# A gated-delta-rule stage: one fp32 product with a tile of ones becomes two fp32r products of exact parts

### What is the reference?

```python
beta = jax.nn.sigmoid(b.astype(jnp.float32))
g = -jnp.exp(a_log.astype(jnp.float32)) * jax.nn.softplus(a.astype(jnp.float32) + dt_bias)
...
g = jnp.cumsum(chunks(g), axis=-1)
tri_incl = jnp.tril(jnp.ones((CHUNK, CHUNK), bool))
tri_strict = jnp.tril(jnp.ones((CHUNK, CHUNK), bool), -1)
decay = jnp.exp(jnp.where(tri_incl, g[..., :, None] - g[..., None, :], -jnp.inf))
lower = jnp.where(tri_strict, jnp.einsum('nbhid,nbhjd->nbhij', k_beta, k) * decay, 0.0)
...
attn = jnp.where(tri_incl, jnp.einsum('nbhid,nbhjd->nbhij', q, k) * decay, 0.0)
```

### What was edited?

The gates of each block of four tiles are split on VectorE into an fp32r part (`gate_hi`) and the rest (`gate_lo`). GpSimd multiplies the mask of zeros and ones by each part, into two tiles of fp32r. TensorE multiplies an fp32r tile of ones by both, into the same accumulation. VectorE copies the tile of ones once, early in the stage.

```diff
@@ -196,7 +196,9 @@
         ident_b = s.sb("ident_b", [HEADS * NB, BASE, BASE])
         eps_l2 = s.sb("eps_l2", [P, 1])
         half_pi, freq = s.sb("half_pi", [P, 1]), s.sb("freq", [P, 1])
-        cums = s.sb("cums", [P, HEADS, P])
+        cums_hi, cums_lo = s.sb("cums_hi", [P, HEADS, P], F32R), s.sb("cums_lo", [P, HEADS, P], F32R)
+        ones_r = s.sb("ones_r", [P, P], F32R)
+        gate_hi, gate_lo = s.sb("gate_hi", [P, TILES, HEADS], F32R), s.sb("gate_lo", [P, TILES, HEADS], F32R)
         eg_last = s.sb("eg_last", [P, 4, HEADS, 2])
         sq = s.sb("sq", [P, HEADS, P])
         ssq = s.sb("ssq", [P, 2 * HEADS])
@@ -244,7 +246,7 @@
         lat_stored = [s.sem(f"lat_stored{n}") for n in range(2)]
         pos_loaded, angle, abs_done, packed_done = (s.sem(n) for n in ("pos_loaded", "angle", "abs_done", "packed_done"))
         rate_done, pre = s.sem("rate_done"), s.sem("pre")
-        cums_done = s.sem("cums_done")
+        cums_done, gate_split, ones_made = s.sem("cums_done"), s.sem("gate_split"), s.sem("ones_made")
         k_turned, q_turned, turned_done = s.sem("k_turned"), s.sem("q_turned"), s.sem("turned_done")
         eg_done, qeg_done, dif_done, dec_done = s.sem("eg_done"), s.sem("qeg_done"), s.sem("dif_done"), s.sem("dec_done")
         ssq_done, log_done, root_done, newton = (s.sem(n) for n in ("ssq_done", "log_done", "root_done", "newton"))
@@ -525,7 +527,9 @@
 
                 reached(pool, turned_done, m)
                 pool.wait_ge(pre, PRE * (m // PER_BLOCK + 1))
-                pool.tensor_tensor(cums[:], each(upto[:]), heads(of(m, GATE)), ALU.mult).then_inc(cums_done, 1)
+                pool.wait_ge(gate_split, 2 * (m // PER_BLOCK + 1))
+                pool.tensor_tensor(cums_hi[:], each(upto[:]), heads(gate_hi[:, m].bitcast(F32)), ALU.mult).then_inc(cums_done, 1)
+                pool.tensor_tensor(cums_lo[:], each(upto[:]), heads(gate_lo[:, m].bitcast(F32)), ALU.mult).then_inc(cums_done, 1)
 
             def decayed(m):
                 if own(m):
@@ -615,8 +619,11 @@
                     pe.transpose(b2[:, h], value(m, h), ident[:])
                 reached(pe, L_done, m)
                 reached(pe, attn_done, own_of(m))
-                pe.wait_ge(cums_done, m + 1)
-                pe.matmul(flat(b3), ones[:], cums[:].rearrange("p h f -> p (h f)"), start=True, stop=True).then_inc(turned_done, 1)
+                pe.wait_ge(cums_done, 2 * (m + 1))
+                if m == 0:
+                    pe.wait_ge(ones_made, 1)
+                pe.matmul(flat(b3), ones_r[:], cums_lo[:].rearrange("p h f -> p (h f)"), start=True, stop=False)
+                pe.matmul(flat(b3), ones_r[:], cums_hi[:].rearrange("p h f -> p (h f)"), start=False, stop=True).then_inc(turned_done, 1)
 
             def p_gram_k(m):
 
@@ -1058,7 +1065,11 @@
                     dve.tensor_scalar(ba[:, :, 0:HEADS], ba[:, :, 0:HEADS], 1.0, None, ALU.add).then_inc(pre, 1)
                     dve.wait_ge(pre, n + 10)
                     dve.reciprocal(column(turn, BETA), ba[:, :, 0:HEADS]).then_inc(pre, 1)
+                    tiles = slice(PER_BLOCK * turn, PER_BLOCK * (turn + 1))
+                    dve.tensor_copy(gate_hi[:, tiles], soft[:, 2]).then_inc(gate_split, 1)
                     dve.tensor_copy(column(turn, GATE), soft[:, 2]).then_inc(pre, 1)
+                    dve.wait_ge(gate_split, 2 * turn + 1)
+                    dve.tensor_tensor(gate_lo[:, tiles], soft[:, 2], gate_hi[:, tiles].bitcast(F32), ALU.subtract).then_inc(gate_split, 1)
                 if add is not None:
                     n, w = PRE * add, PER_BLOCK * HEADS
                     view = lambda k: flat(b1)[:, w * k:w * (k + 1)].rearrange("p (t h) -> p t h", h=HEADS)
@@ -1193,6 +1204,8 @@
 
             x_low(0, 0)
             w_low(0)
+            dve.wait_ge(const_sem, 3)
+            dve.tensor_copy(ones_r[:], ones[:]).then_inc(ones_made, 1)
             for k in range(1, KD):
                 x_low(0, k)
             w_low(1)
```

### Where does the old version spend its time?

One profiled execution on the slowest core, in us unless ns is written; L12 is line 12 of the kernel. 1 busy time (PEld: TensorE's weight loads), 2 busy tenths in 40 slices (PEclk: granted clock), 3 DMA queues, 4 the chain that ended last, 5 costly groups with the idle time before them and its releaser, 6 DMA issues. The chain is left out here.

```text
span 1099.9 us, 15648 instructions; the slowest of 8 cores (1087.1 to 1099.9 us)
## 1 busy us (share of the span) xinstructions
PE 942.6 (86%) x5658; PEld 808.5 (74%) x5658; DVE 647.5 (59%) x1155; ACT 504.5 (46%) x1109; POOL 273.3 (25%) x575
## 2 busy tenths in 40 slices
PE   5997788999999999889983656799978799999977
PEld 4786577787787878778972434688867699998855
DVE  3783665667775777576744775344435655554473
ACT  3574544655665544565334534223333344444342
POOL 4800554345333545445500321000000000000001
PEclk9998998999999999999996767899998799999989
DMA  6445122421232211212005313000008255566621
GB/s 170 136 119 160 55 74 65 155 72 53 71 95 77 85 57 57 86 53 82 20 4 160 112 29 135 1 1 1 1 5 311 93 178 188 176 189 187 194 79 38
DMA packets 53804, 105.12 MB, mean 96 GB/s; under 512 B 22492, under 2 KB 23772, under 8 KB 53472
## 3 DMA queue, kind: packets, MB, share of 16 engines
q1 hardware_dynamic: 53728, 104.13, 31.2%
HBM read 94.28 MB, written 9.83 MB: 95 GB/s over the span
## 5 line engine op out<-in xcount | busy, mean ns | idle before, releaser
L562 PE MATMUL pre_h<-pre_x_hi,pre_w_lo 128*128 128x512 f32 (+1 forms) x440 | 187.0, 425 | 21.8 <-DVE pre_w_lo L1014 10.7
L564 PE MATMUL pre_h<-pre_x_hi,pre_w_hi 128*128 128x512 f32 (+1 forms) x440 | 165.7, 377 | 0.0
L563 PE MATMUL pre_h<-pre_x_lo,pre_w_hi 128*128 128x512 f32 (+1 forms) x440 | 165.2, 375 | 0.0
L2201 DVE TENSOR_TENSOR tail_w_lo<-early_w_raw,tail_w_hi 128x1024 fp32r<-128x1024 f32 x84 | 102.5, 1225 | 89.3 <-ACT tail_w_hi L2138 89.2
L2138 ACT ACTIVATE tail_w_hi<-early_w_raw 128x1024 fp32r<-128x1024 f32 x84 | 88.4, 1057 | 94.3 <-PE tail_high_ps L2081 45.8
L562 PEld LDWEIGHTS pre_h<-pre_x_hi,pre_w_lo 128*128 128x128 f32 x440 | 85.0, 193 | 43.6 <-issue 12.3
L1014 DVE TENSOR_TENSOR pre_w_lo<-pre_w_raw,pre_w_hi 128x1024 fp32r<-128x1024 f32 x55 | 70.8, 1289 | 62.6 <-ACT pre_w_hi L790 62.4
L2108 PE MATMUL tail_low_ps<-tail_xT_hi,tail_w_lo 128*128 128x256 f32 x352 | 100.6, 286 | 2.4 <-issue 2.4
L2109 PE MATMUL tail_low_ps<-tail_xT_lo,tail_w_hi 128*128 128x256 f32 x352 | 100.5, 285 | 0.0
L2110 PE MATMUL tail_low_ps<-tail_xT_hi,tail_w_hi 128*128 128x256 f32 x352 | 100.4, 285 | 0.0
L564 PEld LDWEIGHTS pre_h<-pre_x_hi,pre_w_hi 128*128 128x128 f32 x440 | 84.4, 192 | 15.6
(11 more groups left out here) (335 smaller groups left out, 2197.4 us busy)
## 6 DMA issues: line engine op xcount, KB each, us to landing
early_w_raw<-w_tail SPq DMA_DIRECT2D x84, 512.0 KB, 4.0
pre_w_raw<-w_in SPq DMA_DIRECT2D x55, 512.0 KB, 4.0
pre_x_raw<-xT SPq DMA_DIRECT2D x32, 256.0 KB, 5.9
scratch_blocks_L<-pre_L SPq DMA_DIRECT2D x12, 256.0 KB, 2.1
scratch_hT<-pre_lat_out SPq DMA_DIRECT2D x8, 256.0 KB, 4.0
lat_kv<-scratch_hT SPq DMA_DIRECT2D x4, 512.0 KB, 6.0
tail_affine<-affine SPq DMA_DIRECT2D x1, 2048.0 KB, 13.4
lat_w_raw<-w_uq SPq DMA_DIRECT2D x3, 512.0 KB, 5.7
```

The lines of the kernel that those rows point to most:

```text
L562: pe.matmul(acc, w_lo[:, slot, ws], x_hi[:, k, cols], start=(k == 0), stop=False)
L563: pe.matmul(acc, w_hi[:, slot, ws], x_lo[:, k, cols], start=False, stop=False)
L564: op = pe.matmul(acc, w_hi[:, slot, ws], x_hi[:, k, cols], start=False, stop=(k == KD - 1))
L2201: dve.tensor_tensor(w_lo[:, u % RING], w_raw[:, u % RAW], w_hi[:, u % RING].bitcast(F32), ALU.subtract).then_inc(w_lo_done, 1)
```

### What were the times without the change?

| | before |
|---|---|
| time, median of 3 (range) | 1099.75 us (1097.95 to 1100.85) |
| profiled execution: span of the slowest core | 1099.9 us |
| spans of the 8 cores | 1087.1 to 1099.9 us |
| PE busy, share of the span | 942.6 us, 86% |
| DVE busy | 647.5 us, 59% |
| ACT busy | 504.5 us, 46% |
| POOL busy | 273.3 us, 25% |
| the fp32 product, PE records | 32 of 594 ns (two for each product) |
| `cums` on POOL | 16 of 1.03 to 1.49 us |

### What did the forecast say?

TensorE was taken to set the pace in the first stage's sixteen steps (busy 96.4 of 100 us). 4.8 us gained less 1.5 lost gave 3.3 saved: 1096.4 us, range 1093.2 to 1100.3.

### Did it help?

The edit cost 0.95% of the run time.

The changed kernel takes 1109.50 us (median), the kernel before 1099.75: 1.0095 times as long, 95% interval 1.0077 to 1.0114. It is slower by about 10 us, where 3.3 us less had been forecast.

What follows compares the result with a forecast made beforehand.

Steps and rivals of the forecast that it cites:

- The size of the product: First stage, TensorE's queue: fp32 product holds about 0.86 us, two fp32r products 0.46; 0.40 us saved a step.
- three quarters of 6.4 us: First stage's sixteen steps: of 6.4 us saved on TensorE, 4.8 us lands, since most remaining waits move with TensorE.
- 1 us for VectorE beside GpSimd: First stage: GpSimd's second masked tile slows VectorE operations beside it, in few steps; 1 us lost.
- strongest way to the other side: Second masked tile meets a convolution in most steps, VectorE loses 12.8 us, 8.5 shows; about 1102; slower had chance 0.11.
- The split of the gates: On VectorE, two added 128x16 operations for each of four blocks, with a semaphore hop; under 0.5 us in all.

### Why was the prediction wrong?

The change replaced one fp32 product in each of sixteen steps by two fp32r products of split parts, and had GpSimd write two masked tiles a step for them in place of one. A gain of 3.3 us was forecast; the kernel became 9.75 us slower (1109.50 against 1099.75, 1.0095 times).

**The main cause is GpSimd's second masked tile.** With nothing but such a second tile added to the kernel before, into a tile that nobody reads, it took 1107.34 us against 1100.25 (1.0069, 1.0044 to 1.0095). With the fp32r products but only one masked tile it took 1102.69 (1.0024, 1.0001 to 1.0046). 0.69% and 0.24% make 0.93%, where 0.95% was measured. That they add up so well is in part chance, as they do not do it step by step. In the profiled executions (mean of four cores) steps 6 and 10 of the sixteen (numbered from 0) are together 3.1 us longer in the changed kernel, and 2.9 with the second tile alone: these are the tile's. Steps 5 and 9 are together 2.9 us longer too; there the second tile alone adds nothing, and the fp32r products with one tile make it 4.2. What lengthens those is that the products are done earlier, as told below.

**The size of the product was right.** The fp32 product was put at 0.86 us and the pair at 0.46, 0.40 saved. The trace has 0.39 from the transposes ahead of it to the second projection product behind it, and with one masked tile the steps in which TensorE's waits stay at 0.6 us fell from 29.18 to 28.78 us.

**The step that failed first: that three quarters of 6.4 us would land,** because TensorE was busy for 96 of 100 us and its waits would move with it. A busy share of 96% over several steps hides that they have different limits. Of the eight steps in the middle of the stage half end on TensorE, and with one masked tile those gave 0.4 to 0.5 us each. In the other half TensorE waits for VectorE's parts of the solve, the tiles `Z` and `U`, which stand behind a convolution or the gates on VectorE's queue; there an earlier TensorE only waits longer. That was seen with GpSimd's mask of the decays held back in these steps until `Z` or `U` was written, so that it could not meet the convolution there: with the fp32r products (and one tile) they took the same time as with the fp32 product, and TensorE's waits in each were 0.3 to 0.4 us longer. As a whole these two kernels took 1093.0 and 1092.8 us (mean of four cores). And the earlier sums had a price: ScalarE's decays and GpSimd's mask came 0.4 us earlier beside the convolution. In one step the mask started 1.27 us behind the convolution's start in place of 1.66, ran ahead of its last part instead of behind it, and TensorE's wait went from 0.54 to 1.83 us.

**The second that failed: 1 us for VectorE beside GpSimd.** The forecast had seen three convolution operations take 3.88 us for 2.33 beside GpSimd's wide work. It held that for rare, put 1 us for it, and gave a slower kernel a chance of 0.11; a second tile that meets the convolution in most steps was its strongest way to the other side, 8.5 us lost and a time of 1102. The second tile alone costs about 7 us, and not by way of the convolution: between the first and the last product the convolution operations took 65.9 us with it and 65.7 without (mean of eight cores). It holds up what stands behind them on VectorE's queue: the first operation of the gates took 1.01 us for 0.16 in steps 6 and 10, a weight split 1.78 for 1.23 in step 4, and TensorE's waits behind them grew by about 0.85 and 0.55 us. So the 8.5 us came near the 7 by luck. What is delayed is small: VectorE's busy time on the slowest core grew by 11.6 us in 648, of which the new operations themselves are about half. But it lies on the way to `Z` and `U`: TensorE's waits between the first and the last of these products grew from 34.7 to 44.9 us (mean of eight cores). And behind longer waits the granted clock falls to the lower level: after one of 3.83 us (1.70 before) it was 0.57 to 0.58 for 4 us, and eight products took 2.08 us for 1.16. Counted as length times what the clock lacked of full, waits included, this makes up to 12.8 us over the stage, against 7.9 before. The forecast had no term for the clock.

The Trainium skill says of this, on the page "SBUF — State Buffer", section "SBUF: two separate sides", that VectorE (with two SBUF inputs) and GpSimd share a port pair which is an exclusive lock, held for the whole instruction, and that the loser fully blocks. The trace agrees: the convolution, which reads two SBUF tiles, took 5.38 us beside three wide GpSimd operations of 3.3 us together, 3.05 more than alone, and GpSimd's mask took 1.79 us for 1.26 where the convolution was first. With the second tile alone VectorE's operations that read a PSUM bank kept their times (`Z` 22.6 us in all, 22.7 before; the updates of `U` 21.7 in both).

**The split of the gates** was put at under 0.5 us. Alone it left the kernel at 1099.11 us against 1100.25 (1.0010, 0.9985 to 1.0034): right, nothing that can be told.

The earlier mask has a part in step 12 too, where it was not held back in the kernels of 1093.0 and 1092.8 us. With the fp32r products it starts 0.3 us earlier, meets two operations of the convolution in place of one, and TensorE's wait for `Z` grows from 3.1 to 4.3 us; the step is 1.3 us longer, nearly as much as the four steps that end on TensorE had given together (1.4).

What stays open: the rest of step 12, which took 18.51 us in the kernel before and 19.86 with nothing but the gates split, at the same wait of 3.1 us, and what the change does to the first four steps and the last two, where single profiled executions of like kernels differ by 1 us and more. No run isolates these.

### What carries over to other kernels?

Ask of each step which wait ends last, before multiplying a saving by the number of steps: an engine at 96% still had half of its steps in the middle of the stage paced by another, and a saving there only lengthens a wait, or moves a third engine's work into a worse place. An elementwise operation on GpSimd is not free because GpSimd is idle three quarters of the time: it is paid by VectorE's operations on SBUF tiles beside it, even one of 128x16, at the place where something waits for them. A longer wait of TensorE costs more than its length when the clock falls behind it, as it did here behind 3.83 us.

### What did the hardware show unexpectedly?

Who is held up between VectorE and GpSimd turns on less than 0.1 us. In steps 5 and 9 of the kernel before, GpSimd's mask of the decays started 0.03 to 0.04 us behind the last operation of the convolution in four of sixteen cases (eight cores, two steps), took its 1.27 us, and that operation took 1.85 us for 0.75; in eleven it started 0.07 to 0.17 us behind, the operation took 0.75 and the mask 1.71 to 1.82. In step 5 of the changed kernel's slowest core the mask won, GpSimd's three operations went through in a row (1.26, 1.03 and 1.03 us, no longer than alone) and the convolution took 5.38 us. Five steps later the convolution had started 0.21 us ahead of the mask, and both sides took turns:

```profile
408.60 3.87 DVE L1038 SCALAR_TENSOR_TENSOR pre_conv<-pre_h_pad,pre_taps,pre_conv 128x512 f32<-128x512 f32 x3
408.81 1.67 POOL L358 TENSOR_TENSOR pre_dec<-pre_dif,pre_below 128x512 f32<-128x512 f32 x1 [8.09 <-ACT pre_dif L913]
...
410.44 1.48 POOL L531 TENSOR_TENSOR pre_cums_hi<-pre_upto,pre_gate_hi 128x512 fp32r<-128x512 f32 x1
411.88 1.48 POOL L532 TENSOR_TENSOR pre_cums_lo<-pre_upto,pre_gate_lo 128x512 fp32r<-128x512 f32 x1
412.39 1.01 DVE L1059 TENSOR_TENSOR pre_soft<-pre_ba,pre_bias 128x16 f32<-128x16 f32 x1
```

Here GpSimd's operations are stretched (1.48 us for 1.03) and the convolution takes 3.87 us. A VectorE operation on 128x16 then waits for the last of them, 1.01 us for 0.16: it is held for 0.85 us, as long as the operations on 128x512 are (1.64 for 0.75).
